# Down projections: the last slot of a unit accumulated one PSUM bank after the other

### What does this kernel compute?

```python
def _swiglu(h, w1, w3, w2):
    return (jax.nn.silu(h @ w1) * (h @ w3)) @ w2
...
lat = lat + 0.5 * ml[2] * _swiglu(_modulate(lat, norm_ffn1_g[l], ml[0], ml[1]), *ffn1)
...
return jnp.concatenate([a_out, b_out], axis=-1) @ w_out, s_f, s_b
...
x = x + y
h = rms_norm(x, norm_mlp[layer])
x = x + jnp.square(jax.nn.relu(h @ w_mlp_up[layer])) @ w_mlp_down[layer]
```

### Which lines change?

In a down phase the last slot of a unit now does all kb of bank 0 first, then all kb of bank 1; a new semaphore `first_done` tells of the end of bank 0. DVE reads bank 0 on that signal, ahead of the weight remainder, and bank 1 after it. ACT takes bank 0 (its square, or HH where the phase feeds the next) ahead of the weight split and bank 1 behind it. Where a unit is one slot, that slot is also the one that waits for the blocks of GH and GL.

```diff
+            def block_by_block(slot, par, j, N, src_hi, src_lo, nk, start, each):
+                for m in range(2):
+                    w = slice(P * m, P * m + P)
+                    for kb in range(nk):
+                        if m == 0:
+                            slot_half(slot, kb)
+                            if each is not None:
+                                each(kb)
+                        mm = three(bank(2 * par + m)[:, 0:N], WH[:, j, kb, w], WL[:, j, kb, w], src_hi(kb), src_lo(kb),
+                                   start and kb == 0, kb == nk - 1)
+                    if m == 0:
+                        mm.then_inc(first_done, 1)
+                return mm
...
                         elif kind == "down":
                             g_hi, g_lo = (G2H, G2L) if ph["gate"] is None else (GH, GL)
-                            mm = fm_slot(slot, j, j, N, lambda kb: g_hi[:, kb, 0:N], lambda kb: g_lo[:, kb, 0:N],
-                                         nk=ph["kin"], each=g_block if j == 0 else None)
+                            mm = block_by_block(slot, j, j, N, lambda kb: g_hi[:, kb, 0:N], lambda kb: g_lo[:, kb, 0:N],
+                                                ph["kin"], True, g_block if j == 0 else None)
...
 # body_of_two_slot_units, its second slot
+                        mm = block_by_block(it * 4 + (ph["slot"] + 2 * v + 1), v, 1, NL, lambda kb: G2H[:, 8 + kb, :],
+                                            lambda kb: G2L[:, 8 + kb, :], KB, False,
+                                            (lambda kb: g_block(8 + kb)) if v == 0 else None)
...
  # ACT, feeding_down
-                    after_slot(ph, it, per * v + per - 1, 2 * per)
+                        if m == 0:
+                            after_slot(ph, it, per * v + per - 1, 2 * per)
...
  # ACT, down
-                        after_slot(ph, it, s, 2 * ph["per"])
-                        if ph["squares"] and s % ph["per"] == ph["per"] - 1:
+                        if not (ph["squares"] and s % ph["per"] == ph["per"] - 1):
+                            after_slot(ph, it, s, 2 * ph["per"])
+                        else:
                             v = s // ph["per"]
-                            act.wait_ge(bank_read[v], it * 2 + (ph["unit"] + 2 + BANK_CREDIT))
                             for m in range(2):
+                                if m:
+                                    after_slot(ph, it, s, 2 * ph["per"])
+                                act.wait_ge(bank_read[v], it * 2 + (ph["unit"] + m + 1 + BANK_CREDIT))
                                 act.wait_ge(sq_used, it * 4 + (sq0 + 2 * v + m - 1))
...
  # DVE, down
-                        for s in range(per):
+                        for s in range(per - 1):
                             after_slot(ph, it, per * v + s, 2 * per)
-                        if v == 0:
-                            rows_copy(ph, it)
-                        dve.wait_ge(mm_done, it * (2 * per) + (ph["slot"] + per * v + per))
                         for m in range(2):
+                            if m == 0:
+                                dve.wait_ge(first_done, it * 2 + (done + v + 1))
+                            else:
+                                after_slot(ph, it, per * v + per - 1, 2 * per)
+                                if v == 0:
+                                    rows_copy(ph, it)
+                                dve.wait_ge(mm_done, it * (2 * per) + (ph["slot"] + per * v + per))
```

More of the change, by code:

```diff
@@ L315, in build @@
         hi_ready, lo_ready = sem("hi_ready"), [sem("lo_ready0"), sem("lo_ready1")]
-        mm_done = sem("mm_done")
+        mm_done, first_done = sem("mm_done"), sem("first_done")
         bank_read = [sem("bank_read0"), sem("bank_read1")]
@@ L646, in body_of_two_slot_units @@
                         pe.wait_ge(bank_read[v], it * 2 + (ph["unit"] + BANK_CREDIT))
[L647 to L651, removed]
+                        mm = fm_slot(it * 4 + (ph["slot"] + 2 * v), v, 0, NL, lambda kb: G2H[:, kb, :],
+                                     lambda kb: G2L[:, kb, :], stop=False, each=g_block if v == 0 else None)
+                        mm.then_inc(mm_done, 1)
+                        mm = block_by_block(it * 4 + (ph["slot"] + 2 * v + 1), v, 1, NL, lambda kb: G2H[:, 8 + kb, :],
+                                            lambda kb: G2L[:, 8 + kb, :], KB, False,
+                                            (lambda kb: g_block(8 + kb)) if v == 0 else None)
+                        mm.then_inc(mm_done, 1)
                         if ph["feeds"] and 2 * it + v:
@@ L661, in weights_phase @@
                     repeat(pe, ph["slots"] // 2, body, loop and not ph["squares"] and not ph["feeds"])
+                if kind == "down":
+                    n.skip(first_done, 4)
                 if kind == "ffn_up":
@@ L1499, in feeding_down @@
                         after_slot(ph, it, s, 2 * per)
-                    dve.wait_ge(mm_done, ph["slot"] + per * (u + 1))
                     for m in range(2):
                         kb = 2 * u + m
+                        if m == 0:
+                            n.take(first_done)
+                        else:
+                            dve.wait_ge(mm_done, ph["slot"] + per * (u + 1))
                         x, b = X[:, kb, 0:N], bank(2 * v + m)[:, 0:N]
@@ L1508, in feeding_down @@
                         ins.then_inc(bank_read[v], 1)
-                    for m in range(2):
-                        kb = 2 * u + m
                         n.take(hh_ready)
@@ L1520, in down @@
                     return feeding_down(ph)
-                N, per = ph["tokens"], ph["per"]
+                N, per, done = ph["tokens"], ph["per"], n.at(first_done)
                 def body(it):
                     for v in range(2):
-                        for s in range(per):
+                        for s in range(per - 1):
                             after_slot(ph, it, per * v + s, 2 * per)
-                        if v == 0:
-                            rows_copy(ph, it)
-                        dve.wait_ge(mm_done, it * (2 * per) + (ph["slot"] + per * v + per))
                         for m in range(2):
+                            if m == 0:
+                                dve.wait_ge(first_done, it * 2 + (done + v + 1))
+                            else:
+                                after_slot(ph, it, per * v + per - 1, 2 * per)
+                                if v == 0:
+                                    rows_copy(ph, it)
+                                dve.wait_ge(mm_done, it * (2 * per) + (ph["slot"] + per * v + per))
                             for s, t in streams(N):
```

### What did one profiled run look like?

The page is one execution under the profiler, slowest core; times in us unless marked ns, Lnnn a source line. Parts: engine busy times, 40 slices in busy tenths (PEclk is TensorE's granted clock), DMA queues, the critical chain, the costliest instruction groups (busy, mean ns, idle before and its releaser), DMA issues. The chain is left out here.

```text
span 2907.8 us, 42727 instructions
## 1 busy us (share of the span) xinstructions
PE 2708.7 (93%) x16745; PEld 2349.0 (81%) x16745; DVE 1166.8 (40%) x1750; ACT 1065.8 (37%) x1456; POOL 686.5 (24%) x276
## 2 busy tenths in 40 slices
PE   6999998999989999989999988889999679996999
PEld 3888776978867878867788778779989579995999
DVE  3222224235542222242222356554354546544644
ACT  2322133534323222233222246335454344343443
POOL 0222121220012222212222212014444124441343
PEclk8999998999999999999999999899999889997999
DMA  5343352320023333423343424114555125541454
GB/s 224 136 171 139 113 158 110 131 102 30 1 73 131 137 130 133 151 106 130 130 139 138 155 97 160 44 59 174 175 197 188 57 73 181 180 175 58 145 182 151
DMA packets 57567, 375.37 MB, mean 129 GB/s; under 512 B 6191, under 2 KB 11079, under 8 KB 13160
## 3 DMA queue, kind: packets, MB, share of 16 engines
q1 hardware_dynamic: 56380, 371.58, 35.9%
q10 hardware_dynamic: 1068, 2.11, 0.6%
HBM read 370.51 MB, written 3.16 MB: 129 GB/s over the span
## 5 line engine op out<-in xcount | busy, mean ns | idle before, releaser
L1274 POOL TENSOR_TENSOR WL<-RAW,WH 128x1024 fp32r<-128x1024 f32 x272 | 686.3, 2523 | 2208.4 <-ACT WH L944 2208.4
L944 ACT ACTIVATE WH<-RAW 128x1024 fp32r<-128x1024 f32 x544 | 545.7, 1050 | 1104.4 <-PE PSA L503 1096.1
L1297 DVE TENSOR_TENSOR WL<-RAW,WH 128x1024 fp32r<-128x1024 f32 x272 | 344.3, 1266 | 1307.1 <-ACT WH L944 1307.1
L501 PE MATMUL PSA<-HH,WH 128*128 128x256 f32 (+1 forms) x2400 | 818.5, 341 | 25.1 <-DVE HL L1380 23.5
L502 PE MATMUL PSA<-HL,WH 128*128 128x256 f32 (+1 forms) x2400 | 807.9, 337 | 0.0
L503 PE MATMUL PSA<-HH,WL 128*128 128x256 f32 (+1 forms) x2400 | 806.4, 336 | 0.0
L501 PEld LDWEIGHTS PSA<-HH,WH 128*128 128x128 f32 x2400 | 460.1, 192 | 91.3 <-issue 43.7
L501 PE MATMUL PSA<-GH,WH 128*128 128x256 f32 (+1 forms) x1536 | 505.4, 329 | 3.3 <-DVE GL L1315 3.3
L502 PE MATMUL PSA<-GL,WH 128*128 128x256 f32 (+1 forms) x1536 | 498.1, 324 | 0.0
L503 PEld LDWEIGHTS PSA<-HH,WL 128*128 128x128 f32 x2400 | 460.1, 192 | 46.9
L503 PE MATMUL PSA<-GH,WL 128*128 128x256 f32 (+1 forms) x1536 | 497.7, 324 | 0.0
(11 more groups left out here) (244 smaller groups left out, 2175.3 us busy)
## 6 DMA issues: line engine op xcount, KB each, us to landing
RAW<-in_weights SPq DMA_DIRECT2D x272, 1024.0 KB, 4.8
ADA<-in_w_ada SPq DMA_DIRECT2D x65, 1024.0 KB, 4.8
Zada<-in_w_ada SPq DMA_DIRECT2D x7, 1024.0 KB, 13.3
scratch_bias<-BREL ACTq DMA_DIRECT2D x1, 2048.0 KB
TB<-scratch_bias SPq DMA_DIRECT2D x1, 1536.0 KB, 11.5
X<-in_x SPq DMA_DIRECT2D x1, 1024.0 KB, 9.2
X<-in_ctx SPq DMA_DIRECT2D x1, 1024.0 KB, 12.9
MC<-in_c_sums SPq DMA_DIRECT2D x1, 1024.0 KB, 6.8
```

The lines of the kernel that those rows point to most:

```text
L501: pe.matmul(out, a_hi, b_hi, start=start, stop=False)
L944: act.activation(WH[:, j, 4 * h:4 * h + 4, :], RAW[:, j, 4 * h:4 * h + 4, :], ACT.Copy)\
L1274: pool.tensor_tensor(WL[:, j, 4:8, :], RAW[:, j, 4:8, :], WH[:, j, 4:8, :].bitcast(F32), ALU.subtract)\
L1297: dve.tensor_tensor(WL[:, j, 0:4, :], RAW[:, j, 0:4, :], WH[:, j, 0:4, :].bitcast(F32), ALU.subtract)\
```

### How fast was the old version?

| what | value |
|---|---|
| median of 3 runs | 2914.35 us (2913.06 to 2916.91) |
| the profiled execution | 2909.61 us, span 2907.8 us |
| PE busy | 2708.7 us, 93% of the span |
| DVE, ACT, POOL busy | 1166.8, 1065.8, 686.5 us (40%, 37%, 24%) |
| matmuls with GH or GL, 1536 of each of three kinds | 505.4, 498.1 and 497.7 us |
| idle of PE ahead of those, until DVE wrote GL | 3.3 us |
| mean granted TensorE clock | 0.959 of full speed |

### Faster or slower?

Change in run time: +0.76%.

The change made the kernel slower. Timed in turns with the kernel before, 6 runs each, it took 2934.86 us (2933.49 to 2937.74) against 2912.81 us: 22.05 us more, ratio 1.0076 with a 95% interval of 1.0063 to 1.0089. The profiled executions were 2936.88 us (span 2935.1) and 2909.61 us (span 2907.8), 27.3 us apart.

What follows compares the result with a forecast made beforehand. The prediction took PE (TensorE), busy 93% of the span, to bound the kernel where the change acts. Its terms summed to +19.5 - 2, about +18 us, giving 2932 us, range 2920 to 2944.

Steps and rivals of the forecast that it cites:

- The three feed-forwards at 512 columns: First slots of their down phases: PE waits for late GL blocks, costing 3 x (0.7 + 0.7 + 2.1) = 10.5 us.
- The fourth, at 256 columns: Feed-forward with shorter matmuls, probably holding such waits before the change already; estimated to cost 4 us more.
- The output projections after the mixers and the axial attention: These chase GL like the down phases, costing about 5 us.
- The early square at the norms: At five norms bank 0's square waits for a buffer PE's sum frees after the slot; gain some 0.4 us each.
- The phases that feed the next one: Feeding phases hide their reads behind the next slot; no size was given.

### Why was the prediction right, and where its sizes were off?

The prediction was 2932 us, 18 more than before, in a range of 2920 to 2944; 2934.86 us was measured, 22.05 more. Direction and main cause were right. **Main cause:** in the first slot of a down phase TensorE starts while the last blocks of GL, the low part of its input, are still being made. Doing all of bank 0 first, it reaches them after half as many matmuls and stands until they are there: its waits for GL grew from 3.3 to 20.1 us. With both banks by turns again in just those waiting slots, and everything else as changed, the kernel took 2909.98 us, a little less than the 2913.12 of before; with the new order on TensorE alone it took 2939.82.

- *The three feed-forwards at 512 columns: 10.5 us of waits (0.7, 0.7 and 2.1 each).* Measured 0.69, 0.69 and 2.10, 10.4 us in all. The matmul spacing and the finish of GL in one timeline were enough to work this out. Only the split was off: in the part of six blocks 1.8 us were forecast at the fifth block and 0.3 at the sixth, and the 2.10 us stood all at the fifth.
- *The fourth, at 256 columns: about 4 us.* This term was mis-sized. Idle time alone rose by 5.7 us (8.93 against 3.27), as the matmuls take half as long there while GL comes no sooner: PE goes on 5.1 us after the slot's start at 512 columns (426.55 to 431.63 us of the trace, a part of six blocks) and 5.0 at 256 (2018.49 to 2023.52, a part of eight). The slow clock behind these three stalls cost 5.1 us more in the profiled run. With the new order in the waiting slots at 256 columns only, the kernel took 2916.87 us, 6.9 more than with both banks by turns in all waiting slots.
- *The output projections after the mixers and the axial attention: about 5 us.* Mis-sized as well: one wait of 0.71 us, and none is listed at the other two in the trace of the changed kernel.
- *No term for TensorE's clock.* This one was missing. Behind the three stalls of 2.6 to 3.6 us the granted clock was 0.51 to 0.64; together with one stall of 2.10 us that cost 6.8 us in the profiled run. With matmuls that nobody reads in six of the stalls the clock stayed at 1.00 behind all six, and the kernel took 2926.24 us, 10.7 less than the change in the same runs; 13.8 us of loss were left. The Trainium skill (TensorE: Matmul & The Clock Gate, "What's actually happening") says that the array's clock is halved when it has been idle and that activity releases it. The traces agree, with 0.51 behind an idle stretch of 3.6 us and 1.00 behind the same stretch filled.
- *The early square at the norms gains little, since it waits for a buffer that TensorE frees only after the whole slot: 0.4 us at each of five norms.* The wait was there: ScalarE sat 6.32 us for it, and the last square ended 0.17 us later, not 0.4 us earlier, mainly because the sum that frees the buffer, put at 0.6 us, takes two matmuls: the square started 1.16 us after they began (468.07 to 469.23 us). The step was mis-sized the other way too, as it stopped at the square. Behind it only one sum of squares is left instead of two, and it ran faster, 1.12 us for two matmuls where four had taken 3.30, at a granted clock of 1.00 against 0.58. From the last matmul to the variance it took 8.61, 8.47, 8.47 and 8.47 us at the four norms at 512 columns, and 7.12, 7.13, 7.13 and 7.33 after; at the fifth, at 256 columns, 5.33 and 5.74, a loss of 0.4. That is 5.3 - 0.4 = 4.9 us where 2 were forecast. Part of it is the clock that the last sum happened to meet: with both banks by turns in the waiting slots, and these norms as changed, the same stretches took 7.97, 8.08, 7.83 and 7.18 us, with the sum at 0.50 to 0.60 in the first three, and 5.75 at the fifth, a gain of 2.5 us. Timed, that kernel gained 3.1 us, and the new order on VectorE and ScalarE is worth 2.2 to 4.7 us (the kernel with the new order on TensorE alone less the whole change, which cost 24.5 and 22.05 us in two sets of runs).
- *The phases that feed the next one hide their reads: no term.* Over the second block, where they lie, the lag behind the kernel before went from 28.5 us (a weight split at 2165.49 and 2193.97 us) to 27.6 (one at 2884.87 and 2912.48), so neither a cost nor a gain above 1 us shows there.

In sum, from the profiled run: the waits cost 18.4 us more from the start of one matmul to that of the next (16.8 us by the idle time that the profile lists), the slow clock behind stalls 6.8 us, and 4.9 us were gained, which is 20.3 us. Timed were 22.05 us, and 24.5 in a second set of runs; the two profiled executions lie 27.3 us apart. The rest stays open. In the trace it lies partly where no work differs: from the projection into the first mixer to the end of that mixer the lag behind the kernel before grew from 3.4 us (a weight split at 499.42 and 502.78 us) to 6.6 us (a copy by ScalarE at 792.59 and 799.21), and for 20 us in it (640 to 660 us, before 637 to 657) the clock was 0.91 against 1.00.

That the forecast of 18 us came so near is partly luck. It had 4.3 us too much cost for the output projections and the axial attention and 2.9 us too little gain at the norms. Against these stood 1.7 us too little idle time at 256 columns, 1.6 us by which idle time understates the waits, and 6.8 us for the clock.

### What carries over to other kernels?

An order of accumulation is also an order of demand. Finishing one PSUM bank first brings its output forward by half a slot, but asks for every input block in half the time; before changing it, set the arrival of the last input beside the moment at which each order wants it, and keep the old order in the slots that chase a producer. Here that kept the gain and removed the loss (2909.98 us). A wait on TensorE can also cost more than its length, as the matmuls behind it may run at half clock. And an early consumer is early only if its own buffers are free: the square that was moved forward waited for a sum that had not moved.

### What did the runs show of the hardware?

A stall of 2.10 us did not always lower the clock. In the first trace of the changed kernel the clock stayed at 1.00 behind the one at 431 us, while the one at 1232 us was followed by 1.7 us of loss; in a second trace of the same kernel the one at 430 us was followed by a slow stretch too. With the new order in the waiting slots at 256 columns only, the clock stayed at 1.00 behind a stall of 2.65 us, where the changed kernel had 0.64 behind one of 2.64 us. The clock granted to work that did not change also differed from run to run: the same sum of squares at a norm ran at 1.00 in one kernel and at 0.50 to 0.60 in another. A difference of 2 or 3 us between two single traces of this kernel is therefore not by itself an effect of the code.
